# Attention scores in two pieces of 384 keys, eleven homes for the last layer's expert weights

## The chip, the cores and the metric

The kernel runs on one core of one Trainium2 chip. The metric is the device time of one execution in microseconds; before the change it is 2162.28 us, the median of three runs (2160.83 to 2163.79).

## The reference

The reference is a two-layer backbone with 256 context tokens and 512 latent tokens of width 1024, in float32. Each layer has a mixer (a bidirectional state-space scan, differential attention and latent attention side by side, joined by one output projection) and then a mixture of 16 experts in which every expert picks its own tokens. Latent tokens attend to all 768 keys, context tokens to the 256 context keys. The last layer returns latent tokens alone, so it has no context queries and no context rows in its experts. What the change touches is this part:

```python
# differential attention: 4 heads, two score maps of depth 32 for each
s1 = einsum('bqhd,bkhd->bhqk', q1, k1) * scale      # for latent queries: 768 keys
s2 = einsum('bqhd,bkhd->bhqk', q2, k2) * scale
amap = softmax(s1) - lam * softmax(s2)
o = einsum('bhqk,bkhd->bqhd', amap, v)
# after the mixer: residual, then the experts on the normed rows, then the residual again
x = x + mod_l[2] * rmsnorm(m_l, norm_mix_post[l])
f_l = expert_choice_ffn(modulate(rmsnorm(x, norm_ffn_pre[l]), ...), router_w[l], router_b[l],
                        w_gate[l], w_up[l], w_down[l])   # 16 experts, each 1024x1024 three times
x = x + mod_l[5] * rmsnorm(f_l, norm_ffn_post[l])
```

## The kernel before, in words

Tokens are handled in tiles of 128: two context tiles (t below `CT`) and four latent ones. Each engine has its own program, written out by hand; they meet at semaphores. SP (the `sync` program) issues the weight loads in one fixed order and waits, before each, until the buffer that it overwrites is free. POOL (`gpsimd`) issues the row stores, gathers and scatters.

**The attention units.** One head and one query tile are a unit u: 24 units in layer 0 (16 of them latent), 16 in layer 1. A unit's two score maps m lie in two PSUM tiles of 1024 columns (two banks of 512). `map_scores` (line 2392) fills them with matmuls that contract over 32 rows only. `spans(t)` cuts the 768 keys into 512 and 256. The first piece (n = 0) uses array rows 0 to 31 for m = 0 and 32 to 63 for m = 1, the second (n = 1) rows 64 to 95 and 96 to 127:

```python
for n, (c0, c1) in enumerate(spans(t)):
    for m in range(2):
        j, r = unit("score", u, m), slice(64 * n + 32 * m, 64 * n + 32 * m + 32)
```

Then VectorE takes each map's maximum (`map_maxima`, line 1577), ScalarE the exponentials with their sum (`map_exps`, line 1078), VectorE weighs the two maps (`diff_weigh`, line 1593), TensorE turns the result (line 2223), ScalarE copies it, TensorE multiplies it with the values (`diff_values`, line 2403) and does a share of the latent projections (`latent_part`, line 2414). The four PSUM tiles go round over the jobs, so the scores of unit u + 2 need the tiles of u + 1, which `map_exps(u + 1)` frees.

**The expert weights.** Layer l has 96 blocks of 2 MB: for each expert two halves of gate and up, and two of down (`expert_blocks`). Block n of the last layer goes to home n mod 10 of

```python
LAST_HOMES = [0, 1, "dead", "wide", 2, 3, "a", "b", "c", "d"]
```

Homes 0 to 3 are the ring buffers, the others are stretches of SBUF that are dead by then. Before the first block of a home SP waits for that (line 755 on): "wide" for the end of the scans, 2 and 3 for the last output projection (`block_used`), "a", "b" and "c" for `aff_ready` (router probabilities) and for the stores of the normed rows (`s_hst`), "d" for the end of the routing phase (`CHOICE_DONE`). From block 10 on it waits for `let_go(l, n - 10)`, the release of the block that lay there. TensorE's `gate_up` (line 2903) and `down` (line 2940) use the blocks in order; each expert's rows come by an indirect gather on POOL (line 801), which is waited for at line 2842.

**The tail of the last mixer.** For each of the four latent tiles TensorE does the output projection (line 2751), VectorE adds it to the residual `Xt(t)` (line 2023, `x_ready`), ScalarE norms it (line 996, `xn_ready`), and POOL stores the normed rows to HBM (line 884) for the gathers. `Xt(t)` stays in SBUF until the end.

**The end.** While the last blocks are used, ScalarE's queue loads the sums of the other 15 experts back (`load_sums`, line 1364). TensorE adds the last expert's rows tile by tile (lines 3030 and 3034), VectorE scales and adds the residual (lines 2151 and 2154), and SP stores the output (line 777).

Of the kernel before, what the change touches and what calls it, by code (L numbers as in the profile page):

```python
# [21 lines left out]
AX_X = mybir.AxisListType.X  # L22

P = 128
D = 1024
# [28 lines left out]
LAST_HOMES = [0, 1, "dead", "wide", 2, 3, "a", "b", "c", "d"]  # L54
# [88 lines left out]
def spans(t):  # L143

    return ((0, CTX),) if t < CT else ((0, 512), (512, TOK))

# [213 lines left out]

def expert_turns(l, b):

    return len([n for n in range(6 * NE) if n % XRING[l] == b])
# [56 lines left out]
def build(nc, T, out):  # L420
    JOB = JOBS
    with ExitStack() as ctx:
# [188 lines left out]
        def expert_banks(l):  # L611
# [8 lines left out]
                      "wide": ((0, 2, X[:, 0:2048]), (2, 4, ar(4096, 2048))),  # L620
                      "a": ((0, 4, ar(0, 4096)),),
                      "b": ((0, 4, ar(6144, 4096)),),
                      "c": ((0, 2, ar(10240, 2048)), (2, 4, ar(m1, 2048))),
# [4 lines left out]
        LET_GO = [expert_blocks(l)[1] for l in range(DEPTH)]  # L628

        def expert_block(l, n):  # L630


            b, turn = n % XRING[l], n // XRING[l] + 1
            if l == DEPTH - 1:
                b = LAST_HOMES[b]
            if b in range(RING):
                return [(0, 4, ring[b][:, :])], ring_full[b], 16 * (block_base(l) // RING + PRE_BLOCKS // RING + turn)
            if l < DEPTH - 1:
                pieces = extra_homes[b - RING]
                return pieces, extra_full[b - RING], 16 * len(pieces) * (l * expert_turns(0, b) + turn)  # L640
            return last_homes[b], last_full[b], 16 * len(last_homes[b]) * turn
# [52 lines left out]
        def _(sp):  # L694
            def load(dst, src, signal):
                sp.dma_start(dst, src).then_inc(signal, 16)

            def block_used(l, b):

                for part, i in itertools.product(range(3), range(4)):  # L700
                    if b == ada_load(part, i):
                        j = rows_job(l, part, i)
                        sp.wait_ge(*J.filled(j) if j is not None else (half_used, rows_signalled(l, part, i)))
                        return
                if b == 17:
                    sp.wait_ge(S["z_full"], stored(l))
                    return
                if b == 6:
                    sp.wait_ge(S["mla_filled"], 4 * (l + 1))
                    return  # L710
                n = len(query_tiles(l))
                if b >= 18:
                    j = tail_job(JOB[l, "tail"], n, "out", n - 1)
                elif b in (10, 15):
                    j = conv_job(l, 3 if b == 10 else 5)
                else:
                    name, k = {4: ("qk", 3), 5: ("v", 0 if l else 1)}[b]
                    j = JOB[l, name] + k
                sp.wait_ge(*J.filled(j))

            for l in range(DEPTH):
# [29 lines left out]
                for n, (w, e, b) in enumerate(BLOCKS[l]):  # L751
                    home = LAST_HOMES[n % XRING[l]] if l == DEPTH - 1 else n % XRING[l]
                    if n >= XRING[l]:
                        sp.wait_ge(*let_go(l, n - XRING[l]))
                    elif home in range(RING):
                        block_used(l, PRE_BLOCKS - RING + home)
                    elif home == "dead":
                        sp.wait_ge(*J.filled(JOB[l, "mv"] + 1))
                        sp.wait_ge(S["q_roped"], l + 1)
                        sp.wait_ge(*J.filled(ada_job(l, 2, 3)))  # L760
                    elif home == "wide":
                        for s in (dve_ph, act_ph, pool_ph):
                            sp.wait_ge(s, PHASES * l + SCANS_DONE)
                    elif home == "d":
                        for s in (dve_ph, act_ph):
                            sp.wait_ge(s, PHASES * l + CHOICE_DONE)
                    else:
                        sp.wait_ge(S["aff_ready"], l + 1)
                        sp.wait_ge(s_hst, 16 * (NT - CT) * (l + 1))
                        sp.wait_ge(s_hsc, 16 * CT)  # L770
                    pieces, full, _ = expert_block(l, n)
                    for k0, k1, buf in pieces:
                        sp.dma_start(buf.rearrange("p (k n) -> p k n", k=k1 - k0),  # L773
                                     wts[w][e][:, 4 * b + k0:4 * b + k1, :]).then_inc(full, 16)
            for t in range(CT, NT):
# [6 lines left out]
        def _(pool):  # L782
# [42 lines left out]
            for l in range(DEPTH):  # L825
# [51 lines left out]
                for i, t in enumerate(q):  # L877
                    if l < DEPTH - 1 and i == nq - 1:
# [3 lines left out]
                        gather_ctx(1)  # L882
                    pool.wait_ge(S["xn_ready"], (l + 1) * NT + stored(l) - nq + i + 1)
# [44 lines left out]
        def _(act):  # L928
# [109 lines left out]
            for l in range(DEPTH):  # L1038
# [31 lines left out]
                def map_exps(u):  # L1070

                    nk = n_keys(q[u % nq])
                    if u >= 2:
                        act.wait_ge(*J.filled(unit("turn", u - 2)))
                    for m in range(2):
                        j, c = unit("score", u, m), 2 * (u % 2) + m
                        act.wait_ge(*a.next(S["negmax"]))
                        act.activation(PD[u % 2][m][:, 0:nk], J.tile(j)[:, 0:nk], ACT.Exp,  # L1078
# [368 lines left out]
        def _(dve):  # L1447
# [56 lines left out]
            for l in range(DEPTH):  # L1504
# [62 lines left out]
                def map_maxima(u):  # L1567

                    nk = n_keys(q[u % nq])
                    for m in range(2):  # L1570
                        j, c = unit("score", u, m), 2 * (u % 2) + m
                        dve.wait_ge(*J.filled(j))
                        if nk > 512:
# [3 lines left out]
                        dve.tensor_reduce(nmax[:, c:c + 1], J.tile(j)[:, 0:nk], AX_X, ALU.max,  # L1577
# [570 lines left out]
                def normed_and_summed(t):  # L2148
# [4 lines left out]
                    dve.wait_ge(*v.next(dve_step))  # L2153
                    TT(Xt(t), Xt(t), Fa[:, t, :], ALU.add).then_inc(S["x_ready"] if l + 1 < DEPTH else S["out_ready"], 1)
# [26 lines left out]
        def _(pe):  # L2181
# [158 lines left out]
            for l in range(DEPTH):  # L2340
# [43 lines left out]
                def map_scores(u):  # L2384
# [4 lines left out]
                    for n, (c0, c1) in enumerate(spans(t)):  # L2389
                        for m in range(2):  # L2390
                            j, r = unit("score", u, m), slice(64 * n + 32 * m, 64 * n + 32 * m + 32)
                            ins = mm(J.tile(j)[:, c0:c1], QH[h][r, t * P:(t + 1) * P], KH[h][r, c0:c1], start=True, stop=True)  # L2392
# [705 lines left out]
```

## Time and profile before

| | us |
|---|---|
| median of 3 runs | 2162.28 |
| the profiled execution, whole | 2168.7 |
| its span, first to last instruction | 2166.7 |
| TensorE busy (share of span) | 1921.7 (89%) |
| VectorE, ScalarE, POOL busy | 634.9, 504.1, 212.4 |
| bytes moved | 534.52 MB, mean 247 GB/s |

All rows come from that one profiled execution, which was 6.4 us longer than the median of the timed runs. Times in rows are microseconds from the start of its span. The span goes through layer 0's mixer (to about 600 us), its experts (to about 1180), layer 1's mixer (to about 1635) and its experts and the end. PE is TensorE, PEld its weight loads, DVE VectorE, ACT ScalarE; L2392 is line 2392 of the kernel. A float32 matmul appears as two records.

### The profile page before, as it was taken

The numbers are of one execution on the slowest core, as the hardware profiler recorded it, in microseconds if no ns is written. First come the engines' busy times: TensorE is split into PE (matmuls) and PEld (weight loads), VectorE is DVE, ScalarE is ACT, GpSimd is POOL, SyncE is SP. The second block draws the span as 40 slices with busy tenths as digits, with TensorE's granted clock in tenths as the row PEclk, the third lists the DMA queues.
The fourth block names the chain that finished last, engine by engine and source line by source line (L and its number), as shares of the span: only waits on it lengthen the run. The fifth ranks groups of instructions, "written<-read, shape, count | busy, mean of one in ns | idle before, by whom it ended". The sixth has DMA issues, their size and how long they took to land. (4 is left out here: it accounts for less than half of the span.)

```text
span 2166.7 us, 25290 instructions
## 1 busy us (share of the span) xinstructions
PE 1921.7 (89%) x10620; PEld 922.6 (43%) x10620; DVE 634.9 (29%) x1198; ACT 504.1 (23%) x999; POOL 212.4 (10%) x231
## 2 busy tenths in 40 slices
PE   5998999979979999999998999999694987777776
PEld 2656465544423333333334856655341332232222
DVE  2257552363341111111114366523523100000002
ACT  3145451442210000000004155514221000000001
POOL 1300000110011111101102000001100100000000
PEclk9999899999989999999999999999796998899998
DMA  9520303312189999999999123024308999999996
GB/s 347 172 78 2 136 1 122 112 39 78 41 311 402 394 401 394 393 402 394 399 389 364 53 78 137 1 83 151 150 35 332 399 400 406 401 400 405 401 401 264
DMA packets 166913, 534.52 MB, mean 247 GB/s; under 512 B 11208, under 2 KB 19730, under 8 KB 166802
## 3 DMA queue, kind: packets, MB, share of 16 engines
q1 hardware_dynamic: 148720, 487.40, 57.7%
q0 software_dynamic: 17280, 43.36, 6.9%
q10 hardware_dynamic: 802, 2.16, 0.3%
q8 instruction: 85, 1.39, 0.3%
q14 instruction: 26, 0.21, 0.0%
HBM read 507.98 MB, written 24.90 MB: 246 GB/s over the span
## 5 line engine op out<-in xcount | busy, mean ns | idle before, releaser
L2903 PE MATMUL ps<-ring,arena 128*64 128x512 f32 x1040 | 247.7, 630 | 44.3 <-DMA ring<-in_w_up 41.1
L2903 PE MATMUL ps<-arena 128*64 128x512 f32 x816 | 196.3, 632 | 31.7 <-DMA arena<-in_w_up 31.7
L2205 PE MATMUL ps<-arena,ring 128*128 128x256 f32 (+1 forms) x640 | 194.3, 465 | 2.8 <-DMA ring<-in_w_in 2.8
L2903 PEld LDWEIGHTS ps<-ring,arena 128*64 128x64 f32 x1040 | 79.6, 145 | 199.6 <-issue 195.9
L2205 PEld LDWEIGHTS ps<-arena,ring 128*128 128x128 f32 x640 | 122.0, 192 | 75.8 <-issue 62.5
L2113 DVE TENSOR_TENSOR arena<-arena,ps 128x512 f32<-128x512 f32 x32 | 22.0, 688 | 431.2 <-ACT arena L1352 431.2
L2751 PE MATMUL ps<-ring,arena 128*128 128x512 f32 x320 | 142.1, 598 | 1.0 <-ACT arena L1307 0.6
L2903 PEld LDWEIGHTS ps<-arena 128*64 128x64 f32 x816 | 64.0, 145 | 153.1 <-issue 153.1
L1352 ACT ACTIVATE arena<-ps 128x512 f32<-128x512 f32 x32 | 19.1, 597 | 454.7 <-PE ps L2903 454.7
L2940 PE MATMUL ps<-ring,arena 128*64 128x512 f32 x496 | 111.2, 594 | 0.7 <-ACT arena L1375 0.7
L2940 PE MATMUL ps<-arena 128*64 128x512 f32 x480 | 107.7, 594 | 2.9 <-DMA arena<-in_w_down 2.2
L952 ACT ACTIVATE arena<-ps 128x768 f32<-128x768 f32 (+6 forms) x110 | 79.7, 729 | 96.4 <-PE ps L2223 45.4
L819 POOL DMA_INDIRECT expert_sums<-arena,small x31 | 49.5, 1598 | 442.8 <-ACT arena L1359 407.9
L2751 PEld LDWEIGHTS ps<-ring,arena 128*128 128x128 f32 x320 | 59.9, 192 | 70.7 <-issue 69.8
L2866 PE MATMUL ps<-ring,arena 128*32 128x512 f32 x624 | 87.2, 602 | 0.2 <-DVE arena L1934 0.2
L2223 PE MATMUL ps<-const,arena 128*128 128x128 f32 x524 | 78.2, 286 | 8.3 <-DVE arena L1694 5.5
L1359 ACT ACTIVATE arena<-ps,small 128x512 f32<-128x512 f32 x32 | 22.0, 687 | 252.0 <-PE ps L2940 252.0
L1078 ACT ACTIVATE arena<-ps,nmax 128x768 f32<-128x768 f32 (+1 forms) x80 | 64.5, 811 | 68.9 <-DVE nmax L1577 61.9
L2223 PEld LDWEIGHTS ps<-const,arena 128*128 128x128 f32 x524 | 59.1, 144 | 50.2 <-issue 31.4
L1577 DVE TENSOR_REDUCE nmax<-ps 128x1 f32<-128x768 f32 (+1 forms) x80 | 64.3, 846 | 53.0 <-PE ps L2392 52.8
L1930 DVE TENSOR_TENSOR arena<-ps,coef 128x512 f32<-128x512 f32 (+1 forms) x48 | 28.8, 601 | 138.3 <-PE ps L2842 137.4
L2084 DVE TENSOR_TENSOR arena<-arena,ps 64x512 f32<-64x512 f32 x16 | 11.1, 691 | 188.7 <-ACT arena L1348 188.7
(377 smaller groups left out, 2489.1 us busy)
## 6 DMA issues: line engine op xcount, KB each, us to landing
ring<-in_w_up SPq DMA_DIRECT2D x33, 2048.0 KB, 15.9
ring<-in_w_gate SPq DMA_DIRECT2D x32, 2048.0 KB, 21.2
ring<-in_w_down SPq DMA_DIRECT2D x31, 2048.0 KB, 23.2
ring<-in_ada_w SPq DMA_DIRECT2D x24, 2048.0 KB, 10.4
arena<-in_w_down SPq DMA_DIRECT2D x21, 2048.0 KB, 23.2
arena<-in_w_gate SPq DMA_DIRECT2D x19, 2048.0 KB, 19.9
arena<-in_w_up SPq DMA_DIRECT2D x18, 2048.0 KB, 15.8
ring<-in_w_in SPq DMA_DIRECT2D x6, 2048.0 KB, 12.6
```

The lines of the kernel that those rows point to most:

```text
L819: pool.indirect_dma_start(halves_sum[l], at_rows(e, 0), y_l[e % 2], None, compute_op=ALU.add)\
L952: act.activation(dst, src, func, scale=scale).then_inc(*J.free(j))
L1078: act.activation(PD[u % 2][m][:, 0:nk], J.tile(j)[:, 0:nk], ACT.Exp, bias=nmax[:, c:c + 1], accum_out=esum[:, c:c + 1]).then_inc(*J.free(j))
L1359: act.activation(y_l[e % 2], px[1][:, 512:1024], ACT.Copy, scale=row_gate[:, e:e + 1]).then_inc(S["y_lat"], 1)
L1577: dve.tensor_reduce(nmax[:, c:c + 1], J.tile(j)[:, 0:nk], AX_X, ALU.max, negate=True).then_inc(S["negmax"], 1)
L1930: TT(x4, src.rearrange("p (c h n) -> p c h n", h=parts, n=n), cF[:, :, s].rearrange("p (h c) -> p c h", h=parts).unsqueeze(3) .to_broadcas ...
L2205: ins = mm(o[0:n, c0:c1], w[:, k, col:col + n], hT[:, k, c0:c1], start=k == 0, stop=k == KD - 1)
L2223: ins = pe.transpose(o[:, k * P:(k + 1) * P], src(k), ident)
L2751: ins = mm(o[:, hf * 512:(hf + 1) * 512], mix, wo[hf][:, k, :], start=k == 0, stop=k == KD - 1)
L2866: ins = mm(px[1][32 * i:32 * i + 32, 0:512], xc[e % 2][:, at:at + CAP_C], w[c][:, hf * 512:hf * 512 + 512], start=b + c == 0, stop=b * c == 3)
L2903: ins = mm(px[0][hf * 64:hf * 64 + 64, col:col + 512], xl[e % 2][:, at:at + CAP_L], w[c][:, hf * 512:hf * 512 + 512], start=b + c == 0, st ...
L2940: ins = mm(px[1][hf * 64:hf * 64 + 64, 512:1024], hT_l[0][:, at:at + CAP_L], w[c][:, hf * 512:hf * 512 + 512], start=b + c == 0, stop=b * ...
```

## The change

- **Scores.** `key_halves` cuts a latent tile's 768 keys into two pieces of 384, and each piece starts at its own bank (column 0 and 512 of the PSUM tile). Maxima and exponentials read both pieces through a two-part pattern (`by_halves`); the exponentials are written as 768 columns in a row, as before. Context tiles are unchanged.
- **Homes.** The last layer has eleven homes, in a new order. "b" and "c" are cut anew and wait only for the last output projection, or for VectorE to have read it. The new home "x" is the four latent residual tiles; it waits until the last tile was turned and normed, and until all four residual tiles have been stored to HBM. "a" waits for the stores of the normed rows. The last block goes to "d" and not to its turn's home, "x".
- **The residual rows.** In the last layer POOL stores each residual tile to HBM before the normed one; after the last weight block SP waits for the last block in "x" to be used and loads the four tiles back; VectorE waits for them before the last additions.

```diff
@@ -51,7 +52,7 @@
 EXTRA = 3
 PHASES, SCANS_DONE, CHOICE_DONE = 6, 4, 5
-LAST_HOMES = [0, 1, "dead", "wide", 2, 3, "a", "b", "c", "d"]
+LAST_HOMES = [0, 1, "dead", "wide", 2, 3, "b", "x", "c", "a", "d"]
 XRING = [RING + EXTRA] * (DEPTH - 1) + [len(LAST_HOMES)]
@@ -145,6 +146,20 @@
+def key_halves(t):
+
+    n = n_keys(t) // 2
+    return ((0, CTX),) if t < CT else ((0, n), (n, 2 * n))
+
+
+def by_halves(ap, t, apart):
+
+    if t < CT:
+        return ap[:, 0:CTX]
+    n = n_keys(t) // 2
+    return ap[:, 0:2 * apart].rearrange("p (b n) -> p b n", b=2)[:, :, 0:n]
+
+
 def stored(l):
@@ -358,9 +373,22 @@
+def block_homes(l):
+
+    if l < DEPTH - 1:
+        return [n % XRING[l] for n in range(6 * NE)]
+    return [LAST_HOMES[n % XRING[l]] for n in range(6 * NE - 1)] + ["d"]
+
+
+def earlier_blocks(l, n):
+
+    homes = block_homes(l)
+    return [i for i in range(n) if homes[i] == homes[n]]
+
+
 def expert_turns(l, b):
-    return len([n for n in range(6 * NE) if n % XRING[l] == b])
+    return block_homes(l).count(b)
@@ -618,21 +646,22 @@
         last_homes = {"dead": ((0, 1, wqu[:, 0:1024]), (1, 2, wkv[:, 0:1024]), (2, 3, kc(K_COS, 1024)), (3, 4, mrows[:, :])),
                       "wide": ((0, 2, X[:, 0:2048]), (2, 4, ar(4096, 2048))),
+                      "x": ((0, 4, X[:, CT * D:NT * D]),),
                       "a": ((0, 4, ar(0, 4096)),),
-                      "b": ((0, 4, ar(6144, 4096)),),
-                      "c": ((0, 2, ar(10240, 2048)), (2, 4, ar(m1, 2048))),
+                      "b": ((0, 2, ar(6144, 2048)), (2, 4, ar(m1, 2048))),
+                      "c": ((0, 4, ar(8192, 4096)),),
                       "d": ((0, 3, ar(m1 + 2048, 3072)), (3, 4, ar(m0 + 3584, 1024)))}
         zero = A[:, arena_cols - 256:arena_cols]
         row_no, row_gate = small[:, 0:32].bitcast(U32), small[:, 32:64]
         BLOCKS = [expert_blocks(l)[0] for l in range(DEPTH)]
         LET_GO = [expert_blocks(l)[1] for l in range(DEPTH)]
+        HOMES = [block_homes(l) for l in range(DEPTH)]
+        TURNS = [[len(earlier_blocks(l, n)) + 1 for n in range(6 * NE)] for l in range(DEPTH)]
         def expert_block(l, n):
-            b, turn = n % XRING[l], n // XRING[l] + 1
-            if l == DEPTH - 1:
-                b = LAST_HOMES[b]
+            b, turn = HOMES[l][n], TURNS[l][n]
             if b in range(RING):
@@ -695,6 +724,10 @@
                 sp.dma_start(dst, src).then_inc(signal, 16)
+            def last_tail(l, kind):
+                n = len(query_tiles(l))
+                return tail_job(JOB[l, "tail"], n, kind, n - 1)
+
             def block_used(l, b):
@@ -749,9 +782,9 @@
                 wts = [T[n][l].rearrange("e (k p) n -> e p k n", p=P) for n in ("w_gate", "w_up", "w_down")]
                 for n, (w, e, b) in enumerate(BLOCKS[l]):
-                    home = LAST_HOMES[n % XRING[l]] if l == DEPTH - 1 else n % XRING[l]
-                    if n >= XRING[l]:
-                        sp.wait_ge(*let_go(l, n - XRING[l]))
+                    home = HOMES[l][n]
+                    if earlier_blocks(l, n):
+                        sp.wait_ge(*let_go(l, earlier_blocks(l, n)[-1]))
                     elif home in range(RING):
@@ -761,6 +794,16 @@
                         for s in (dve_ph, act_ph, pool_ph):
                             sp.wait_ge(s, PHASES * l + SCANS_DONE)
+                    elif home == "b":
+                        sp.wait_ge(*J.filled(last_tail(l, "out")))
+                    elif home == "c":
+                        sp.wait_ge(*J.freed(last_tail(l, "out")))
+                    elif home == "x":
+                        sp.wait_ge(*J.filled(last_tail(l, "turn")))
+                        sp.wait_ge(S["xn_ready"], (l + 1) * NT + stored(l))
+                        sp.wait_ge(s_xst, 16 * (NT - CT) * DEPTH)
+                    elif home == "a":
+                        sp.wait_ge(s_hst, 16 * (NT - CT) * (l + 1))
                     elif home == "d":
@@ -772,6 +815,9 @@
                         sp.dma_start(buf.rearrange("p (k n) -> p k n", k=k1 - k0),
                                      wts[w][e][:, 4 * b + k0:4 * b + k1, :]).then_inc(full, 16)
+            sp.wait_ge(*let_go(DEPTH - 1, max(n for n in range(6 * NE) if HOMES[DEPTH - 1][n] == "x")))
+            for t in range(CT, NT):
+                load(Xt(t), x_hbm[t * P:(t + 1) * P, :], s_x)
             for t in range(CT, NT):
@@ -880,6 +926,9 @@
                         gather_ctx(0)
                         gather_ctx(1)
+                    if l == DEPTH - 1:
+                        pool.wait_ge(S["x_ready"], 2 * (stored(l) - nq) + i + 1)
+                        pool.dma_start(x_hbm[t * P:(t + 1) * P, :], Xt(t)).then_inc(s_xst, 16)
                     pool.wait_ge(S["xn_ready"], (l + 1) * NT + stored(l) - nq + i + 1)
@@ -1069,13 +1118,14 @@
                 def map_exps(u):
-                    nk = n_keys(q[u % nq])
+                    t = q[u % nq]
+                    nk = n_keys(t)
                     if u >= 2:
                         act.wait_ge(*J.filled(unit("turn", u - 2)))
                     for m in range(2):
                         j, c = unit("score", u, m), 2 * (u % 2) + m
                         act.wait_ge(*a.next(S["negmax"]))
-                        act.activation(PD[u % 2][m][:, 0:nk], J.tile(j)[:, 0:nk], ACT.Exp,
+                        act.activation(by_halves(PD[u % 2][m], t, nk // 2), by_halves(J.tile(j), t, 512), ACT.Exp,
                                        bias=nmax[:, c:c + 1], accum_out=esum[:, c:c + 1]).then_inc(*J.free(j))
@@ -1566,15 +1616,15 @@
                 def map_maxima(u):
-                    nk = n_keys(q[u % nq])
+                    t = q[u % nq]
                     for m in range(2):
                         j, c = unit("score", u, m), 2 * (u % 2) + m
                         dve.wait_ge(*J.filled(j))
-                        if nk > 512:
+                        if t >= CT:
                             dve.wait_ge(*v.next(S[f"late_keys{m}"]))
                         if u >= 2:
                             dve.wait_ge(*J.freed(unit("score", u - 2, m)))
-                        dve.tensor_reduce(nmax[:, c:c + 1], J.tile(j)[:, 0:nk], AX_X, ALU.max,
+                        dve.tensor_reduce(nmax[:, c:c + 1], by_halves(J.tile(j), t, 512), AX_X if t < CT else AX_XY, ALU.max,
                                           negate=True).then_inc(S["negmax"], 1)
@@ -2151,6 +2201,8 @@
                                              GBf[l][1 if t < CT else 0], ALU.mult, ALU.mult).then_inc(dve_step, 1)
                     dve.wait_ge(*v.next(dve_step))
+                    if not ctx_on:
+                        dve.wait_ge(s_x, 16 * (NT + NT - CT))
                     TT(Xt(t), Xt(t), Fa[:, t, :], ALU.add).then_inc(S["x_ready"] if l + 1 < DEPTH else S["out_ready"], 1)
@@ -2386,10 +2438,10 @@
                     for m in range(2):
                         pe.wait_ge(*J.empty(unit("score", u, m)))
-                    for n, (c0, c1) in enumerate(spans(t)):
+                    for n, (c0, c1) in enumerate(key_halves(t)):
                         for m in range(2):
                             j, r = unit("score", u, m), slice(64 * n + 32 * m, 64 * n + 32 * m + 32)
-                            ins = mm(J.tile(j)[:, c0:c1], QH[h][r, t * P:(t + 1) * P], KH[h][r, c0:c1], start=True, stop=True)
+                            ins = mm(J.tile(j)[:, 512 * n:512 * n + c1 - c0], QH[h][r, t * P:(t + 1) * P], KH[h][r, c0:c1], start=True, stop=True)
                             if n:
```

## Rows read from the trace of the kernel before

**Rows 1.** The page's DMA row: busy tenths of the 16 DMA engines in 40 slices

```profile
DMA  9520303312189999999999123024308999999996
```

**Rows 2.** Windows: engines' busy time, TensorE clock, DMA share, GB/s

```profile
1667.30:2130.20 462.90, 365.98 (x1576) 135.18 (x1572) 32.82 (x47) 28.05 (x46) 37.36 (x30) 0.91 1.03 400
...
1637.00:1644.00 7.00, 0.61 (x2) 0.13 (x2) 5.99 (x23) 0.00 (x0) 0.00 (x0) 0.50 0.67 204
1644.00:1665.00 21.00, 5.37 (x18) 2.43 (x20) 7.38 (x31) 0.60 (x3) 2.97 (x3) 0.50 1.01 405
1665.00:1670.00 5.00, 5.00 (x23) 1.53 (x22) 0.00 (x0) 0.00 (x0) 0.00 (x0) 0.91 0.54 163
```

**Rows 3.** TensorE's waits, 1660 to 2140 us: total, times, longest us

```profile
PE ps L2903 <- DMA arena<-in_w_up: 50.9, 14, 5.5
PE ps L2903 <- DMA ring<-in_w_up: 41.1, 10, 9.7
```

**Rows 4.** SP's issues of last-layer blocks: start, duration, what

```profile
1626.41 0.37 SPq L773 DMA_DIRECT2D ring<-in_w_gate  x1
...
1641.54 0.37 SPq L773 DMA_DIRECT2D arena<-in_w_gate  x1
...
1642.57 9.69 SPq L773 DMA_DIRECT2D arena<-in_w_down  x4
1667.28 0.37 SPq L773 DMA_DIRECT2D ring<-in_w_gate  x1
```

**Rows 5.** Timeline of one latent unit in layer 1; [idle before <-released by]

```profile
1281.31 1.13 PE L2392 MATMUL ps<-arena,resid 32*128 32x512 f32 x8
...
1282.61 1.82 DVE L1577 TENSOR_REDUCE nmax<-ps 128x1 f32<-128x768 f32 x2 [1.04 <-PE ps L2392]
...
1284.37 1.46 PE L2414 MATMUL ps<-ring,arena 128*128 128x368 f32 x4
...
1285.76 1.13 PE L2392 MATMUL ps<-arena,resid 32*128 32x512 f32 x8
```

**Rows 6.** Timeline of a context unit's scores in layer 0

```profile
143.22 0.70 PE L2392 MATMUL ps<-arena,resid 32*128 32x256 f32 x4 [0.45 <-ACT arena L1078]
```

**Rows 7.** Reads by shape: busy us, mean ns | idle before, by releaser

```profile
L1577 DVE TENSOR_REDUCE nmax<-ps 128x1 f32<-128x768 f32 x64 | 58.2, 952 | 33.0 <-PE ps L2392 32.9
L1577 DVE TENSOR_REDUCE nmax<-ps 128x1 f32<-128x256 f32 x16 | 6.0, 419 | 20.0 <-PE ps L2392 19.9
...
L1615 DVE TENSOR_REDUCE ssum<-arena 128x2 f32<-128x384 f32 x5 | 2.7, 548 | 0.1
...
L1078 ACT ACTIVATE arena<-ps,nmax 128x768 f32<-128x768 f32 x64 | 57.0, 896 | 63.0 <-DVE nmax L1577 60.3 <-PE ps L2223 2.7
...
L1078 ACT ACTIVATE arena<-ps,nmax 128x256 f32<-128x256 f32 x16 | 7.4, 469 | 5.9 <-PE ps L2223 4.3 <-DVE nmax L1577 1.6
...
L1012 ACT ACTIVATE arena<-ps 128x704 f32<-128x704 f32 x1 | 0.8, 752 | 0.0
```

**Rows 8.** Timeline of VectorE's maxima early in layer 1's attention

```profile
1253.87 3.54 DVE L1577 TENSOR_REDUCE nmax<-ps 128x1 f32<-128x768 f32 x4
```

**Rows 9.** Timeline around the last tile's row store: VectorE's residual sum, POOL

```profile
1629.50 1.22 DVE L2023 TENSOR_TENSOR resid<-resid,arena 128x1024 f32<-128x1024 f32 x1
...
1634.61 0.53 POOL L884 DMA_DIRECT2D normed_rows<-arena  x1 [15.52 <-ACT arena L996]
...
1652.10 1.03 POOL L801 DMA_INDIRECT arena<-normed_rows,small  x1 [16.88 <-DVE mark L1453]
```

**Rows 10.** Timeline of the end: line 1364's issues and TensorE's first use

```profile
2140.30 0.85 ACTq L1364 DMA_DIRECT2D arena<-expert_sums  x2
...
2147.45 1.98 PE L3030 MATMUL ps<-arena,const 128*128 128x512 f32 x4
```

**Rows 11.** Line 1364 alone: its four loads' times to landing

```profile
DMA to landing us min/median/max: 5.5/6.8/7.9
```

**Rows 12.** Chain that ended last, in order of time: the last weight wait

```profile
2110.24 19.93 DMA arena<-in_w_up
```

More of the change, by code:

```diff
@@ L22 @@
 AX_X = mybir.AxisListType.X
+AX_XY = mybir.AxisListType.XY
 P = 128
```

## The prediction

> **What bounds the kernel now.** I read the page's slices first. The DMA engines are full through most of the two expert stages and nearly empty in both mixers [rows 1], so a saving in a mixer and one in the expert stage are different things. Then the windows: from 1667.3 to 2130.2 us the DMA engines are busy throughout (share 1.03) and move 400 GB/s, while TensorE is busy for 366 of 463 us [rows 2]; its waits there are waits for weights, 92 us in 24 pieces [rows 3]. The last layer's experts are thus bound by the weight stream: it ends when all blocks have passed, and what counts is how many are left when the stream becomes unbroken. SP's issues show the start: blocks for homes 2 and 3 at 1626.4, then nothing until 1641.5, and the first block that reuses a home at 1667.3 [rows 4]. In the attention units I looked at a latent unit's timeline: TensorE starts one unit's scores at 1281.31 and the next at 1285.76 with no idle time between, so a unit lasts 4.44 us and TensorE is its bound [rows 5]. In layer 0 the next scores wait for ScalarE's exponentials instead [rows 6]; that is a ring (scores, maximum, two exponentials, scores) in which the scores' own duration also lies. No wait for weights stands in either mixer's attention.
>
> **Part 1, the scores.** A latent unit issues the same eight records as before, on the same four row strips; only the lengths change, from 512, 512, 256, 256 to four times 384. The strips run side by side: the eight take 1.13 us together, though one 368-column record on the whole array takes about 0.35 us (four in 1.39, from 1284.37 to 1285.76) [rows 5], so eight in a row would take over 2 us. The longest strip decides. A context unit, whose strips are 256 long, takes 0.70 us [rows 6]. 384 lies halfway, so (1.13 + 0.70) / 2 = 0.915 us, a gain of 0.215; I use 0.21. Both bounds, the loop of layer 0 and the busy TensorE of layer 1, hold the scores' time once per unit, so both shrink by it. There are 32 latent units (64 maxima of 768 columns, two for each unit [rows 7]): 32 x 0.21 = 6.7 us.
>
> VectorE must keep up. In the unit of [rows 5] it idles 1.04 us ahead of the maxima, so it is not the next bound at 4.23 us. Where it has other work it is: early in layer 1 it takes four maxima without a pause [rows 8], so those two units gain nothing, and one more unit has the latent rows' squares in it. I take off 0.5 us: **6.2 us** from both attentions. Nothing in the mixers after them waits for weights, and layer 0's expert stage starts from its mixer's end, so the gain is carried on.
>
> The trace does not show reads of PSUM in two pieces of 384. Bounds: at best they cost nothing. At worst each piece pays the fixed part again. From 256 and 768 columns, a maximum is 1.04 ns a column plus 0.15 us, an exponential 0.83 ns plus 0.26 us [rows 7]. The nearest rows say nothing: a reduction over two rows of 192 takes 0.548 us (0.15 + 384 x 1.04 ns = 0.55) and a copy of 704 columns out of two banks 0.752 us, less than 768 exponentials with 0.896 [rows 7]. I take zero.
>
> **Part 2, more blocks ahead of the stream.** Block n of the last layer reuses a home at n = 11 instead of 10. SP's releases come from TensorE's first expert, whose start hangs on its gather, issued at 1652.1 [rows 9]; so block 11 gets the release that block 10 had, at 1667.28 [rows 4], and every block behind it is likewise one place earlier. One block of 2.097 MB at 405 to 410 GB/s is 5.1 us.
>
> This holds if the extra bytes fit ahead of 1669. New there are one block, 5.1 us, and the last residual tile's store, 0.52 MB or 1.3 us (the three others fall into the empty stretch before 1626). The idle time: 7 us at 204 of 405 GB/s leave 3.5 us, 5 us at 163 leave 3.0 [rows 2], together 6.5 against 6.4. It just fits, provided that SP's order leaves no hole. "b" is issued right behind 2 and 3 at 1626.4, three blocks that last until about 1644. "x" waits for the store of the last residual tile. VectorE ends that tile's sum at 1630.7, ahead of the normed row's store at 1634.61, and that store took until 1641.5 beside two blocks, 6.9 us (SP waited for it) [rows 4, 9]: so the new store starts near 1630.8 and "x" goes out near 1638, ahead of the hole. "c" needs nothing more, "a" waits for the normed rows' store, now queued behind the other on POOL (some 1643), "d" as before for 1652 [rows 4]; "x" and "c" cover both. POOL's extra issues are 0.53 us each in time in which it waits [rows 9]. Behind "x" on SP only weight blocks wait.
>
> Two losses. The first gather may land later beside a fuller queue and hold TensorE's start, which dates all early releases: between 0 and 1.2 us, I take 0.3. And after the last block the four residual tiles come back, 2.1 MB or 5.1 us on SP's queue, just when ScalarE's queue loads the sums: issued at 2140.30, the first lands 5.5 us later at 2145.8 [rows 10, 11], and TensorE takes it at 2147.45 [rows 10]. That leaves 1.65 us of slack. The reload is only half done when the sums start; at equal shares the first tile comes some 1.3 us later and fits; at worst it lands only when all 4.2 MB have passed, near 2151.5, 4 us late. I take 0.5, nearer to the equal shares. The additions that need the residual come after 2152, later than either. The last block's new home "d" waits for block 87 instead of 85, two places later, against a queue that runs about 20 us ahead of the landing [rows 12]: no cost. So part 2 gives 5.1 - 0.3 - 0.5 = **4.3 us**.
>
> On this end the Trainium skill has a rule against the change ("DMA: Bandwidth & Descriptors", section "Queues, rings and completion order"): engines take turns between queues, but the increment that tells of a landing is written only after all earlier writes of that engine, whatever queue they are from. No row here shows a ScalarE load beside a busy SP queue; by the rule the first landing drifts behind the reload, and the end would come as in the second case below.
>
> **Sum.** 6.2 + 4.3 = 10.5 us. The profiled execution, 2168.7 us, would become 2158.2. It was 6.4 us above the median of the timed runs, 2162.28, so these would become **2151.8 us**.
>
> **The rivals.**
> - *The reload holds the sums.* For it: the slack of 1.65 us against 5.1 us of new traffic. Against: half the reload has passed by then. At its worst 4.1 us are lost instead of 0.5: 2155.4.
> - *No lead in the stream.* A hole behind "b", or a first expert that starts so late that its releases come a block later. For it: the fit is 6.5 against 6.4 us. Against: five blocks are queued with no wait in sight. Then part 1 alone counts, less 0.5 for the reload: 2156.6.
> - *The scores gain nothing*, because a strip's pass is slower with all four at full length, or ScalarE and VectorE set the unit. Against: the idle 1.04 us; and the 256 further columns of a long strip, half of whose pass already runs beside the short strips, cost 0.43 us in two records [rows 5, 6], no more than on the whole array (2 x 256 x 0.35 / 368 = 0.49). Part 2 alone: 2158.0.
> - *Slower: the second piece pays its start again.* The ring holds one maximum and two exponentials, 0.15 + 2 x 0.26 = 0.67 us longer against 0.21 gained: 32 x 0.46 = 14.7 us lost, 4.3 won, 2172.7. It turns to slower where a read gets longer by over (0.21 + 4.3 / 32) / 3 = 0.11 us. Against it stand the two rows above.
> - *More*: every unit gains in full (6.9) and the stream closes both holes (6.5) without loss: 2148.9.
>
> **How the numbers follow.** Chances: forecast 0.60 (its own range 2149.5 to 2154.5), reload 0.11, no lead 0.10, no gain in the scores 0.09, slower 0.06, more 0.04. A measurement of this kernel tells 0.2%, 4.3 us, from no change: the limit is 2158.0. Faster by more are the forecast, the reload, no lead and more, 0.85; "no gain in the scores" lies on the limit and counts as same, 0.09; slower 0.06. The range leaves out the slower case and the edges of the others: 2147.5 to 2158.
>
> **What would show it.** In the changed profile: eight score records in about 0.92 us and units of 4.2 us; maxima and exponentials as long as before; SP's issues of "b" and "x" by 1640 on the old clock, and the first release wait at block 11 with no idle stretch of the DMA engines before it; the last weight landing about 11 us earlier; line 3030 with little or no wait for the sums. Wrong it would be if the maxima lengthened by over a tenth of a us, if the DMA engines still idled ahead of the first release, or if the time from the last weight landing to the end grew by more than 2 us.

## The result and the profile after

| | before | after |
|---|---|---|
| median of the timed runs, us | 2162.28 | 2153.74 (2149.46 to 2156.46) |
| ratio to before, 95% interval | | 0.9949 (0.9931 to 0.9966) |
| profiled execution: whole, span, us | 2168.7, 2166.7 | 2153.74, 2151.8 |
| bytes moved, MB | 534.52 | 538.72 |

By the ratio the gain is 11.0 us (7.4 to 14.9); the two medians of the table are 8.5 us apart, inside that interval. 10.5 was forecast. The two profiled executions lie 14.9 us apart, 4 us more than the ratio's gain; where these come from is told with the experiments. The changed kernel's lines are numbered some 50 higher: 2392 is 2444 (scores), 1577 is 1627 (maxima), 1078 is 1128 (exponentials), 773 is 816 (SP's weight loads), 884 is 933 (POOL's store of the normed rows, with the new store of the residual in 931), 2903 is 2955 (gate and up), 3030 is 3082 and 1364 is 1414 (the sums).

A latent unit of layer 1 in the timeline of after, TensorE and VectorE:

```profile
1277.72 0.93 PE L2444 MATMUL ps<-arena,resid 32*128 32x384 f32 x8
...
1278.81 1.82 DVE L1627 TENSOR_REDUCE nmax<-ps 128x1 f32<-128x768 f32 x2 [0.84 <-PE ps L2444]
...
1281.97 0.93 PE L2444 MATMUL ps<-arena,resid 32*128 32x384 f32 x8
```

Eight records take 0.93 us instead of 1.13, and the next unit starts 4.25 us later instead of 4.45 [rows 5], again without idle time on TensorE. VectorE's wait shrinks from 1.04 to 0.84 us, by the same 0.2. The reads by shape, and VectorE early in layer 1:

```profile
L1627 DVE TENSOR_REDUCE nmax<-ps 128x1 f32<-128x768 f32 x64 | 58.2, 953 | 27.3 <-PE ps L2444 26.6 <-ACT arena L1001 0.6
...
L1128 ACT ACTIVATE arena<-ps,nmax 128x768 f32<-128x768 f32 x64 | 57.1, 897 | 57.1 <-DVE nmax L1627 55.2 <-PE ps L2275 1.7
```
```profile
1246.81 3.54 DVE L1627 TENSOR_REDUCE nmax<-ps 128x1 f32<-128x768 f32 x4
```

953 and 897 ns, where one piece took 952 and 896 [rows 7]: reading 768 columns as two pieces of 384 costs nothing. The four maxima in a row still take 3.54 us [rows 8].

The end of the last mixer on SP and POOL, and windows around it (columns: window, its length, busy time of TensorE, its weight loads, VectorE, ScalarE and POOL, granted clock, DMA share, GB/s):

```profile
1616.80 0.37 SPq L816 DMA_DIRECT2D ring<-in_w_gate  x1
...
1617.76 1.21 SPq L816 DMA_DIRECT2D arena<-in_w_gate  x2
1630.39 0.37 SPq L816 DMA_DIRECT2D resid<-in_w_up  x1
1630.80 3.85 SPq L816 DMA_DIRECT2D arena<-in_w_down  x2
1642.10 2.88 SPq L816 DMA_DIRECT2D arena<-in_w_gate  x2
1657.60 0.37 SPq L816 DMA_DIRECT2D ring<-in_w_up  x1
```
```profile
1621.41 0.53 POOL L931 DMA_DIRECT2D residual<-resid  x1 [11.91 <-DVE resid L2073]
1624.33 0.53 POOL L933 DMA_DIRECT2D normed_rows<-arena  x1 [2.39 <-ACT arena L1045]
```
```profile
1616.80:1620.80 4.00, 1.48 (x22) 1.09 (x21) 2.20 (x2) 1.78 (x5) 0.00 (x0) 1.00 0.61 220
1620.80:1657.60 36.80, 11.05 (x54) 5.30 (x56) 16.51 (x63) 3.94 (x10) 4.13 (x6) 0.54 1.02 400
...
1657.60:2115.20 457.60, 366.13 (x1576) 134.31 (x1572) 32.80 (x47) 28.07 (x46) 37.40 (x30) 0.91 1.03 402
```

"b" follows 2 and 3 at once (1617.76), "x" (`resid`) comes 13 us later, 9 us after the last residual tile's store was issued at 1621.41, "c", "a" and "d" come in time, and the first block that waits for a release is issued at 1657.60. Between 1620.8 and that release the DMA engines do not idle (share 1.02, 400 GB/s), where before two stretches stood at 204 and 163 GB/s [rows 2]. The page's DMA row shows the same: where before a 0 and an 8 stood ahead of the last row of nines [rows 1], there are a 1 and a 9.

```profile
DMA  9520304112189999999999123024319999999997
```

TensorE's waits for weights in gate and up, 1650 to 2125 us (total, times, longest), are 85.6 us in 22 pieces, for 92 in 24 [rows 3]; the last one in the chain ends 15 us earlier, at 2115.2 (2130.2 before [rows 12]):

```profile
PE ps L2955 <- DMA arena<-in_w_up: 44.1, 10, 9.7
PE ps L2955 <- DMA ring<-in_w_up: 24.3, 8, 4.0
PE ps L2955 <- DMA resid<-in_w_up: 10.7, 2, 5.7
PE ps L2955 <- DMA mod_rows<-in_w_up: 6.5, 2, 3.8
```
```profile
2089.55 25.67 DMA ring<-in_w_up
```

The end, with the sums on ScalarE's queue and TensorE's first use, and line 1414's landings:

```profile
2125.49 0.36 ACTq L1414 DMA_DIRECT2D arena<-expert_sums  x1
...
2132.50 1.98 PE L3082 MATMUL ps<-arena,const 128*128 128x512 f32 x4
```
```profile
DMA to landing us min/median/max: 6.3/7.6/8.7
```

The first sums land 0.8 us later behind their issue than before [rows 11], and TensorE takes them 7.0 us after the issue as it did (7.15 [rows 10]): the slack of 1.65 us has become 0.7, and nothing is lost. From the last weight's landing to the end it is 36.6 us in both traces.

### The profile page after: what moved, and what is told of

Same layout as the page of the kernel before. It is cut to its first block and busy times, and to the rows that moved or that the text cites. A ratio compares the mean times of both kernels' runs of the same rounds, so it can differ in the third digit from the quotient of the medians.

```text
span 2151.8 us, 25296 instructions
## 1 busy us (share of the span) xinstructions
PE 1915.5 (89%) x10620; PEld 921.6 (43%) x10620; DVE 634.8 (30%) x1198; ACT 504.9 (23%) x999; POOL 214.1 (10%) x235
## 2 busy tenths in 40 slices
DMA packets 168001, 538.72 MB, mean 250 GB/s; under 512 B 11272, under 2 KB 19794, under 8 KB 167890
## 5 line engine op out<-in xcount | busy, mean ns | idle before, releaser
L2955 PE MATMUL ps<-ring,arena 128*64 128x512 f32 x1024 | 238.9, 618 | 29.9 <-DMA ring<-in_w_up 10.7
L2955 PE MATMUL ps<-arena 128*64 128x512 f32 x768 | 187.9, 638 | 31.1 <-DMA arena<-in_w_up 13.9
L2803 PE MATMUL ps<-ring,arena 128*128 128x512 f32 x320 | 142.7, 600 | 0.6 <-ACT arena L1357 0.6
L2992 PE MATMUL ps<-arena 128*64 128x512 f32 x488 | 109.7, 594 | 1.4 <-ACT arena L1425 1.4
L2992 PE MATMUL ps<-ring,arena 128*64 128x512 f32 x448 | 101.5, 595 | 3.2 <-DMA ring<-in_w_down 3.2
L2706 PE MATMUL ps<-ring,arena 128*128 128x512 f32 x128 | 64.1, 647 | 3.7 <-ACT arena L1312 3.7
```

Source lines behind the costliest of these rows:

```text
L2706: ins = mm(ps[2][:, 512:1024], hT[:, k, tok], wz[:, k, :], start=k == 0, stop=k == KD - 1)
L2803: ins = mm(o[:, hf * 512:(hf + 1) * 512], mix, wo[hf][:, k, :], start=k == 0, stop=k == KD - 1)
L2955: ins = mm(px[0][hf * 64:hf * 64 + 64, col:col + 512], xl[e % 2][:, at:at + CAP_L], w[c][:, hf * 512:hf * 512 + 512], start=b + c == 0, st ...
L2992: ins = mm(px[1][hf * 64:hf * 64 + 64, 512:1024], hT_l[0][:, at:at + CAP_L], w[c][:, hf * 512:hf * 512 + 512], start=b + c == 0, stop=b * ...
```

## The experiments

Single steps are worth 1 to 7 us, and an interval of a timed ratio is some 5 to 10 us wide. The stages of the traces are steadier: three of them, between first or last starts of the same lines, tell the kernels apart.

| us, from the traces | before | before again | scores alone | homes alone | ten homes | late b | after |
|---|---|---|---|---|---|---|---|
| layer 0, first to last score | 97.00 | 97.00 | 93.74 | 97.01 | 93.68 | 93.69 | 93.86 |
| layer 1, first to last score | 69.33 | 69.33 | 66.74 | 69.34 | 66.83 | 66.73 | 66.77 |
| last output projection's last matmul to the end | 540.96 | 541.04 | 542.33 | 535.84 | 542.92 | 538.18 | 535.62 |

**Each part alone.** The kernel before with the scores' edit only (first cut, against the kernel before), and the changed kernel with the scores as before (second cut, against the changed kernel); the reads of maxima and exponentials go with the loop in both:

```diff
-                    for n, (c0, c1) in enumerate(spans(t)):
+                    for n, (c0, c1) in enumerate(key_halves(t)):
```
```diff
-                    for n, (c0, c1) in enumerate(key_halves(t)):
+                    for n, (c0, c1) in enumerate(spans(t)):
```

> Scores in two pieces of 384 alone, homes as before. Theory (the two parts add up): units of 4.13 us in layer 0 and 4.24 in layer 1, 3.1 + 2.6 = 5.7 us gained by the end of the last mixer, the last expert stage as long as before (from the end of the output projection to the last weight wait about 511 us): 2162.3 - 5.7 = 2156.6 us. Rival 1 (the saving is lost again in a later stage, the whole gain came from the homes): 2162 us. Rival 2 (the scores also shorten what follows them in layer 0, by the 2.3 us that the two traces differ there): 2154.3 us.

> Eleven homes in the new order with the residual stored and reloaded, scores in 512 and 256 as before. Theory: the mixers as before, the last stage 5.3 to 5.5 us shorter (about 505.6 us from the end of the output projection to the last gate and up matmul, DMA engines without a hole from some 3 us after the projection's end): 2162.3 - 5.5 = 2156.8 us. Rival (homes and scores need each other, since an earlier mixer end moved SP's issues): less than 3 us gained, over 2159.5 us.

Measured against before: 0.9970 (0.9958 to 0.9982) and 0.9969 (0.9957 to 0.9982), gains of 6.5 and 6.7 us where 5.7 and 5.5 were expected. In the traces the scores shorten the two attentions by 3.3 and 2.6 us, the homes the last stage by 5.1 us and nothing else. Each part works without the other. Rival 2 of the scores alone is not excluded by the time: its gain of 8 us lies inside the 3.9 to 9.1 us of the interval, and in the trace the stretch between layer 0's attention and its output projection is 7.5 us shorter than before's; more on this stretch below. The last stage of the scores alone is 1.4 us longer than before's; 0.4 us of it is a later start of TensorE's first expert (35.96 us behind the output projection's end, 35.54 before), for the rest no row was found.

**Number or order.** Home "x" left out, with the stores, the reload and the wait for it (only the list is shown); then all eleven, with "b" made to wait as before the change:

```diff
-LAST_HOMES = [0, 1, "dead", "wide", 2, 3, "b", "x", "c", "a", "d"]
+LAST_HOMES = [0, 1, "dead", "wide", 2, 3, "b", "a", "c", "d"]
```
```diff
                     elif home == "b":
-                        sp.wait_ge(*J.filled(last_tail(l, "out")))
+                        sp.wait_ge(S["aff_ready"], l + 1)
+                        sp.wait_ge(s_hst, 16 * (NT - CT) * (l + 1))
+                        sp.wait_ge(s_hsc, 16 * CT)
```

> As the changed kernel, but without home x: ten homes, b, a, c, d behind the ring's, with the early waits of b, c and a; no residual stored or reloaded. Theory (what counts is the bytes ahead of the first release): the four homes behind the ring's run dry before the first expert's release, the DMA engines idle 5 to 6.5 us there, the stage is as long as before: 2153.7 + 5.3 = 2159 us. Rival (the earlier waits, which close the hole behind homes 2 and 3, are what gained): idle time of 3 us at most, 2153.7 + 1.7 = 2155.4 us or less. For the sums, both: without a reload in front the first lands 5.5 us after its issue, not 6.3.

> As the changed kernel, but home b waits, as before the change, for the router's probabilities and for the stores of the normed rows, and everything behind it on SP's queue with it. Theory (a hole ahead of the first release costs its own length, though all eleven homes are there): the DMA engines idle 3 to 5 us behind homes 2 and 3, and the end comes as much later: 2153.7 + 4 = 2157.7 us. Rival (eleven homes are enough, a hole is made up for since TensorE cannot release earlier): 2153.7 us.

Measured: 0.9962 (0.9950 to 0.9975) and 0.9951 (0.9938 to 0.9964), medians of 2156.75 and 2155.04 us. Both lie between what theory and rival gave, so the times don't decide; the traces do. The window ahead of the first release in the trace of ten homes, then SP and the window of the hole in that of the late "b":

```profile
1650.00:1658.00 8.00, 8.00 (x30) 2.42 (x32) 0.00 (x0) 0.00 (x0) 0.00 (x0) 0.80 0.35 99
```
```profile
1617.90 0.51 SPq L818 DMA_DIRECT2D ring<-in_w_up  x1
1633.60 0.88 SPq L818 DMA_DIRECT2D arena<-in_w_gate  x2
```
```profile
1632.00:1637.00 5.00, 0.00 (x0) 0.00 (x0) 4.75 (x19) 0.00 (x0) 0.00 (x0) 0.50 0.67 208
```

With ten homes the queue runs dry: 8 us at 99 of 405 GB/s leave 6.0 us idle, and the last stage is 7.3 us longer than the changed kernel's, no shorter than before's. The early waits alone gain nothing; they move the idle time from behind homes 2 and 3 to the front of the first release. Of the 1.3 us beyond the 6.0, 0.6 is a later start of TensorE's first expert (36.40 us behind the output projection's end for 35.81); for the rest no row was found. With the late "b" there are 5 x (1 - 208 / 405) = 2.4 us of hole, and the stage is 2.6 us longer: a hole costs its length although eleven homes are there. Expected were 3 to 5; SP's wait ended earlier than I thought. Both theories hold, both rivals fall: the gain is the idle time closed, and it takes the eleventh home and the early waits together.

**The reload against the sums.** The changed kernel with a second reload behind the first (cut):

```diff
+            sp.wait_ge(*let_go(DEPTH - 1, max(n for n in range(6 * NE) if HOMES[DEPTH - 1][n] == 0)))
+            for t in range(CT, NT):
+                load(ring[0][:, (t - CT) * D:(t - CT + 1) * D], x_hbm[t * P:(t + 1) * P, :], s_out)
```

> As the changed kernel, but the four residual tiles are loaded a second time, into ring buffer 0, right behind the first reload on SP's queue (2.1 MB more beside the sums on ScalarE's queue). Theory (the two queues share the DMA engines about equally, and a landing is told when the load's own bytes are there): the first sums land 6.3 to 6.8 us after their issue, TensorE takes them 7.0 to 7.5 us after it, the end moves by 0 to 0.5 us: 2153.9 us. Rival (a landing on ScalarE's queue is told only when what SP queued ahead of it has landed; in the changed kernel the first sums landed 0.2 us after the last reload): first landing 11 us after the issue, the end 4 to 5 us later: 2158.2 us.

Measured: 0.9946 (0.9929 to 0.9962), 2151.88 us. In the trace, ScalarE's four sum loads, TensorE's first use, and the landings of SP's eight reloads:

```profile
L1417 ACTq DMA_DIRECT2D arena<-expert_sums x4: 363/450/455, 2125.1 to 2126.5; - x4
...
DMA to landing us min/median/max: 8.1/11.3/13.8
```
```profile
2133.43 1.96 PE L3085 MATMUL ps<-arena,const 128*128 128x512 f32 x4 [1.21 <-DMA arena<-expert_sums]
```
```profile
L725 SPq DMA_DIRECT2D ring<-residual x4: 1074/1157/1245, 2116.1 to 2119.7; - x4
...
DMA to landing us min/median/max: 15.0/16.2/20.6
```

The first sums land 8.1 us after their issue, at 2133.2. The last reload, issued 5.4 us ahead of them, lands at 2119.7 + 20.6 = 2140.3. So the sums are not held until SP's loads are through; the queues share the engines, and each lands with its own bytes. TensorE now waits 1.21 us and the last stage is 1.24 us longer than the changed kernel's: more than the 0 to 0.5 of the theory, since I left out the time between a load's last bytes and its landing, far less than the 4 to 5 of the rival. Over all traces the first sums land 4.2 to 5.5 us after their issue in the four kernels without a reload (4.2 with ten homes, where 5.5 was expected), 6.3 to 6.4 in the seven with one, and 8.1 with two. That the changed kernel's first sums landed just behind the last reload was no sign of a hold.

**Context tiles in halves.** The main line of the edit (cut):

```diff
-    return ((0, CTX),) if t < CT else ((0, n), (n, 2 * n))
+    return ((0, n), (n, 2 * n))
```

> As the changed kernel, and the context tiles' 256 keys in two pieces of 128 as well (8 units, layer 0 alone). Theory (the longest strip decides, the ring holds the scores' time): 128 columns less on a strip, in two passes, as between 512 and 384, so 0.2 us less for each unit: 8 x 0.2 = 1.6 us, 2152.1 us. Rival (with so short pieces the issue of eight records or the second part of the reads takes the place of the columns): 0 us or slower, 2153.7 us or more.

Measured: 0.9955 (0.9936 to 0.9974), 2153.53 us; layer 0's attention 93.48 us, 0.4 less than after's. The theory of 0.2 us for each unit fell by this trace; the time, between the two expectations, does not tell. A context unit's scores and what follows on TensorE in this kernel:

```profile
140.78 0.50 PE L2441 MATMUL ps<-arena,resid 32*128 32x128 f32 x8 [0.43 <-ACT arena L1126]
...
141.48 0.85 PE L2272 MATMUL ps<-const,arena 128*128 128x128 f32 x6 [0.20 <-ACT arena L999]
...
143.55 0.50 PE L2441 MATMUL ps<-arena,resid 32*128 32x128 f32 x8
```

The scores do get 0.2 us shorter (0.70 to 0.50), but then TensorE waits 0.20 us for ScalarE's copy of the previous unit, and the turn starts 0.70 us behind the scores' start as before. The unit stays at 2.77 us. In [rows 6] the scores' own end hid this second wait, due at nearly the same time. The scores themselves went by the longest strip: 0.50, 0.70, 0.93 and 1.13 us for 128, 256, 384 and 512 columns on it, and the last two have the same number of columns in all.

**Where the traces differ by more.** The kernel before was profiled once more (expected text below). Against its first trace it is 1.0 us shorter as a whole, but 2.7 us longer between layer 0's attention and its output projection and 3.1 us shorter between layer 0's experts and layer 1's attention: such shifts come from run to run. The 1.5 us of the second stage thus need no change of the kernel to explain them; of the first stage the second trace says neither of the two things that I had written down, for it lies farther from after's than the first did. What repeats is one stretch of the granted clock. TensorE in layer 0 before and after, 222 to 235 us, 236 to 249, and 434 to 496 (columns: window, its length, TensorE busy, granted clock, DMA share, GB/s):

```profile
222.00:235.00 13.00, 12.84 (x75) 1.00 1.05 390
236.00:249.00 13.00, 13.00 (x18) 0.50 0.23 72
434.00:496.00 62.00, 48.36 (x226) 0.92 0.11 35
```
```profile
222.00:235.00 13.00, 12.83 (x54) 1.00 1.06 380
236.00:249.00 13.00, 11.11 (x49) 1.00 0.00 1
434.00:496.00 62.00, 51.41 (x204) 0.78 0.19 73
```

Before, TensorE runs at 1.2 GHz through the latent attention's projections (236 to 249 us), and after at 2.4. The same eight records of one projection take 4.72 us in the first and 2.74 us in the second:

```profile
245.41 4.72 PE L2495 MATMUL ps<-arena,w_kv_up 128*128 128x512 f32 x8
```
```profile
237.73 2.74 PE L2547 MATMUL ps<-arena,w_kv_up 128*128 128x512 f32 x8
```

The same VectorE instruction that after reaches 3.1 us earlier at 225 us it reaches 9.4 us earlier at 254: 6.3 us for which my sum had no term. In the second window of the next kernels the scores of layer 0 are, in this order, all as before, halved in heads 0 and 1, halved in heads 2 and 3 (one line of the edit; the reads follow it):

```diff
-                    for n, (c0, c1) in enumerate(key_halves(t)):
+                    for n, (c0, c1) in enumerate(key_halves(t) if in_halves(l, h) else spans(t)):   # l == 1; or h < 2; or h >= 2
```

> The kernel before once more, for a second trace of it. If the 2.3 us between layer 0's attention and its output projection and the 1.5 us in layer 0's experts, by which the first trace of before is longer than that of after, are run to run, then this trace lies nearer to after's in these two stages, by over half. If they are the change's, it repeats the first trace of before within 0.5 us in each.

> As the changed kernel, but layer 0's scores in 512 and 256 again; layer 1's in two pieces. In the traces with the old scores TensorE is granted 1.2 GHz from 236 to 249 us in layer 0, 13.4 us in which the latent attention's projections run, and in no trace with the new scores. Theory (layer 0's scores decide it): the stretch is back at 235 to 250 us, layer 0 is 3.3 + 6.3 us later there, layer 1's attention stays at 66.7 us. Rival (chance of a run): no such stretch, layer 0 only 3.3 us later at 255 us. Timed: 2153.7 + 5 = 2158.7 us, since some of the 6.3 us was given back between 430 and 500 us.

> As the changed kernel, but in layer 0 only heads 0 and 1 in two pieces, heads 2 and 3 in 512 and 256. Theory (TensorE's work right ahead of the fall decides): late units as before the change, so the stretch at 1.2 GHz at 236 to 249 us is back. Rival (it depends on when the projections start, and half of the 3.3 us is enough): no stretch. The attention itself ends 1.6 to 1.7 us later than the changed kernel's in both.

> As the changed kernel, but in layer 0 only heads 2 and 3 in two pieces, heads 0 and 1 in 512 and 256. Theory (TensorE's work right ahead of the fall decides): late units as in the changed kernel, no stretch at 1.2 GHz at 236 to 249 us. Rival (what counts is the saving as a whole, or when the projections start): as with heads 0 and 1, whichever that run shows. The attention ends 1.6 to 1.7 us later than the changed kernel's in both.

```profile
236.00:249.00 13.00, 13.00 (x20) 0.53 0.14 43
```
```profile
236.00:249.00 13.00, 11.12 (x50) 1.00 0.00 1
```
```profile
236.00:249.00 13.00, 11.62 (x49) 1.00 0.06 17
```

Timed: 0.9961 (0.9943 to 0.9979), 0.9941 (0.9919 to 0.9963) and 0.9966 (0.9953 to 0.9978). The stretch is back when layer 0's scores are as before, and gone when half of them are halved, whichever half. So it is layer 0's scores, and not the work right ahead of the fall: that theory fell. All four traces with the old scores have the stretch (0.50 to 0.53), and none of the eight others. What in the scores' time sets it off stays open; that it goes by when the projections start, the rival of the run with heads 0 and 1, fits all twelve traces (116.7 us behind the first score in the four, 113.0 to 115.0 in the eight) and was not tested by itself. Part of the 6.3 us is given back: in the third window the clock is 0.92 before and 0.78 after, and at 500 us after's lead is down to 5.3 us. That window differs without a pattern (0.92 with heads 0 and 1 halved, 0.83 with 2 and 3, 0.83 in the second trace of before), but over the whole stretch from layer 0's last score to its output projection the traces agree: 290.1 to 292.8 us in the four with the old scores, 282.6 to 288.0 in the eight others. So in the profiled executions at least 2 us of the gain are the clock's. Whether the timed executions have it is not shown. The four profiled ones with the old scores lie 2.8 to 6.4 us above their kernel's median, the others between 3.7 below and 2.8 above; the kernel with layer 0's scores as before gained 8.4 us (4.5 to 12.3) by its ratio, 2.6 less than the changed kernel where 5 was expected, and layer 0's units alone make 3.3 us; and the timed gain of the scores alone, 6.5 us (3.9 to 9.1), is met by the 5.9 of the units. No version was measurably faster than the changed kernel.

## Why the prediction was right

Its 2151.8 us stood against 2153.74, its gain of 10.5 us against 11.0 by the ratio and 8.5 by the medians, and its two mechanisms were the ones at work: the traces show 5.9 and 5.3 us for them, 11.2 together. That forecast and ratio meet within half a us is luck, with an interval 7.5 us wide and a term of the clock that the sum did not have.

- **Scores.** Halfway between the two lengths gave 0.915 us; 0.93 was measured, a gain of 0.20 and not 0.21 for a unit. From the starts of the same VectorE instructions the attentions gained 3.3 and 2.6 us, 5.9 for 6.2. The zero for reads in two pieces was exact to a nanosecond, so the slower case, which needed 0.11 us more for a read, did not come. That VectorE binds two units early in layer 1 was right too.
- **Homes.** 5.3 us for 4.3. The fit of 6.5 us of idle time against 6.4 of new bytes held. "x" was issued at 1630.4, on the old clock 1640 and not 1638, and "b" covered it. My two losses were none. TensorE's first expert started 0.3 us later in this trace, as taken off (35.81 us behind the output projection's end for 35.54), but not with the homes alone (35.52), and the DMA engines show no idle time for it, with a share of 1.02 and 1.03 on either side of the first release. The sums landed 0.8 us later, within their slack.
- **The terms that did not come** are these two losses of 0.3 and 0.5 us. One account replaces the sum of part 2: idle time closed, 6.5 us, less the new bytes ahead of the stream that are no block, 1.3 us: 5.2.
- **The rule.** The hold that I drew from the Trainium skill ("DMA: Bandwidth & Descriptors", section "Queues, rings and completion order"), that the first sums drift behind the reload, did not come: with 4.2 MB of reload they landed 7 us ahead of its end. The section speaks of earlier writes of an engine; bytes that were only queued ahead did not hold the sums here. That the queues take turns, as the section also says, agrees with the trace.
- **What the sum had no term for** is the clock. Of the 14.9 us between the two traces 11.2 are the two parts; the rest is the stretch at 236 us, 6.3, less 4.0 given back by the end of layer 0's mixer and routing, and 1.5 of the shift behind layer 0's experts.

## What to carry to other kernels

Where a stage is one stream of transfers, count the idle time and the extra bytes ahead of it, and not the buffers or the waits: a further buffer gains a block's time only as far as there is idle time for it to fill. Between two known strip lengths the time of a packed matmul can be read off the trace, but what that saves is a unit's time only while no second wait falls due at the same moment; the context units had one, due just as their scores ended. And a difference of two single traces is the change plus a few us of clock: compare stage by stage, with a second trace of the same kernel beside it.

## What the hardware showed unexpectedly

The granted clock fell to 1.2 GHz while TensorE had been busy for 12.84 of the 13 us before, and stayed there for 13 us in which it was busy throughout. The Trainium skill ("TensorE: Matmul & The Clock Gate", section "Part 1: The HAM clock gate") ties the lower level to an idle engine; these rows show it on a busy one, and gone with 1.6 to 1.7 us less work in the attention ahead. And two queues with loads of 0.5 MB each shared the DMA engines: the sums on ScalarE's queue landed 8.1 us after their issue, 7 us ahead of the loads that SP had queued before them.
